# Block one's attention in pairs of heads, with the softmax sums added on GpSimd

### Which function is being tuned?

```python
def gqa_attention(q, k, v):            # q: 8 heads of 64, k and v: 2 heads of 64, 512 rows
    ...
    def one_block(qblk):
        sc = jnp.einsum('bqkgd,bskd->bkgqs', qblk, k).astype(jnp.float32) * scale
        p = jax.nn.softmax(sc, axis=-1).astype(v.dtype)
        return jnp.einsum('bkgqs,bskd->bqkgd', p, v)

for i in range(DEPTH):                 # DEPTH = 2
    h = rms_norm(x, attn_norm_g[i])
    proj = h @ w_in[i]
    q, k, v, u, vv = jnp.split(proj, split_at, axis=-1)
    ...                                # norms and rotary of q and k
    attn_o = gqa_attention(q, k, v)
    sg_o = spatial_gating(jax.nn.gelu(u), jax.nn.gelu(vv), sg_norm_g[i], sg_w[i], sg_b[i])
    merged = jnp.concatenate([rms_norm(attn_o, attn_out_g[i]), rms_norm(sg_o, sg_out_g[i])], axis=-1)
    x = x + merged @ w_o[i]
    ...                                # the feed-forward part
```

### Which lines change?

Two heads that share their keys and values now go together as a pair, so that there are four rounds in place of eight. The values are kept once, without columns of ones; for each tile of keys two products of 64 columns run, one for each head, each into its half of the partitions of one bank. GpSimd adds the exponentials of a pair's four key tiles, three additions of 128 x 1024 elements (two in the last pair), and a product of 64 columns of ones with what was added gives the softmax sums, again one half of the partitions for each head; in the last pair the fourth tile goes into that product by itself. Logarithm, exponential and scaling then run once for a pair on all 128 partitions. The exponentials of a pair use `probs` and the former place of the queries (`zq`), the additions that of `zk`, `zv`, `t1` and `t2`. Copies of the query halves (`qm`) get four places in place of two, the scores run five halves ahead, and the subtraction that gives the low part of the second key head moves to the projection. The columns of ones are no longer filled, and the values are copied by one instruction in place of four. The core of the diff:

```diff
-            klm = [sb(f"klm{e}", [P, SEQ], F32R, on=on) for e in range(2)]
+            klm = [sb(f"klm{g}", [P, SEQ], F32R, on=on) for g in range(NKV)]
             qab = sb("qab", [P, NQ, 2, SEQ], F32R, on=on)
-            vaug = sb("vaug", [P, NKV, 2, TB, P], on=on)
+            vturned = sb("vturned", [P, TB, P], on=on)
             probs = sb("probs", [P, TB, SEQ], on=on)
-            qm = sb("qm", [P, 2, TB, P], F32R, on=on)
+            qm = sb("qm", [P, 4, TB, P], F32R, on=on)
...
+        pair_probs = [t[:, 2 * i:2 * i + 2, :] for t in (probs, zq) for i in range(2)]
+        pair_sums = (zkv, t12)
+        SUM_BANK = (ACC[0], ACC[1], ACC[1], STAT[0])
...
-                    if h >= 2:
-                        pool.wait_ge(ST_ready.sem, ST_ready.at(L, (h - 1) * TB - 1))
-                    nc.gpsimd.tensor_copy(qm[r:r + 64, h % 2, :, :].rearrange("p b q -> p (b q)"), qab[r:r + 64, h // 2, h % 2, :])\
+                    if h >= 4:
+                        pool.wait_ge(ST_ready.sem, ST_ready.at(L, (h // 2 - 1) * 2 * TB - 1))
+                    nc.gpsimd.tensor_copy(qm[0:64, h % 4, :, :].rearrange("p b q -> p (b q)"), qab[r:r + 64, h // 2, h % 2, :])\
                         .then_inc(qm_ready.sem, 1)
+                def probs_sum(p, j):
+                    n = (p * TB + j + 1) * 2 + 1
+                    pool.wait_ge(P_ready.sem, P_ready.at(L, n))
+                    if j == 0 and p >= 2:
+                        pool.wait_ge(pair_summed.sem, pair_summed.at(L, p - 2))
+                    if (p, j) == (1, 0):
+                        pool.wait_ge(sg_ready.sem, sg_ready.at(L, NS - 1))
+                    if j > 0:
+                        pool.wait_ge(probs_added.sem, probs_added.at(L, 3 * p + j - 1))
+                    nc.gpsimd.tensor_tensor(pair_sums[p % 2][:], pair_probs[0] if j == 0 else pair_sums[p % 2][:], pair_probs[j + 1], ALU.add)\
+                        .then_inc(probs_added.sem, 1)
...
-                added_last = {4: (L, 3), 7: (L, NS + 1)}
                 if L > 0:
-                    added_last[0] = (L - 1, NS + 2)
-                for h in range(NH):
-                    if h in added_last:
-                        pool.wait_ge(osq_used.sem, osq_used.at(*added_last[h]))
+                    pool.wait_ge(osq_used.sem, osq_used.at(L - 1, NS + 2))
+                for h in range(4):
                     query_beside(h)
-                    if h in (3, 6, 7):
-                        pool.wait_ge(qm_ready.sem, qm_ready.at(L, h))
-                    for i in {3: (1, 2, 3), 6: (NS + 1,), 7: (NS + 2,)}.get(h, ()):
-                        mixer_added(i)
+                pool.wait_ge(qm_ready.sem, qm_ready.at(L, 3))
+                for p in range(NQ):
+                    probs_sum(p, 0)
+                    probs_sum(p, 1)
+                    if p == 3:
+                        pool.wait_ge(probs_added.sem, probs_added.at(L, 3 * p + 1))
+                        mixer_added(NS + 1)
+                        mixer_added(NS + 2)
+                        break
+                    probs_sum(p, 2)
+                    pool.wait_ge(probs_added.sem, probs_added.at(L, 3 * p + 2))
+                    if p < 2:
+                        query_beside(2 * p + 4)
+                        query_beside(2 * p + 5)
+                        pool.wait_ge(qm_ready.sem, qm_ready.at(L, 2 * p + 5))
+                    if p == 1:
+                        for i in (1, 2, 3):
+                            mixer_added(i)
+                        pool.wait_ge(osq_used.sem, osq_used.at(L, 3))
...
-                def probs_values(h, kt):
-                    pe.wait_ge(P_ready.sem, P_ready.at(L, h * TB + kt))
-                    if kt == 0 and h >= 2:
-                        pe.wait_ge(ao_ready.sem, ao_ready.at(L, h - 2))
-                    if kt == 0 and h < 2:
-                        pe.wait_ge(vvT_kept.sem, vvT_kept.at(L, NS - 2 + h))
-                    pe.matmul(ps[:, TRN[h % 2], :], vaug[:, h // GROUP, h % 2, kt, :], probs[:, kt, :],
-                              start=(kt == 0), stop=(kt == TB - 1)).then_inc(PV_done.sem, 1)
+                def probs_values(p, kt):
+                    pe.wait_ge(P_ready.sem, P_ready.at(L, (p * TB + kt) * 2 + 1))
+                    if kt == 0 and p >= 2:
+                        pe.wait_ge(ao_ready.sem, ao_ready.at(L, p - 2))
+                    if kt == 0 and p < 2:
+                        pe.wait_ge(vvT_kept.sem, vvT_kept.at(L, NS - 2 + p))
+                    g = 2 * p // GROUP
+                    for e in range(2):
+                        mm = pe.matmul(ps[64 * e:64 * e + 64, TRN[p % 2], :], vturned[:, kt, 64 * g:64 * g + 64], pair_probs[kt][:, e, :],
+                                       start=(kt == 0), stop=(kt == TB - 1))
+                    mm.then_inc(PV_done.sem, 1)
+                def sums_of_pair(p):
+                    last = p == NQ - 1
+                    pe.wait_ge(probs_added.sem, probs_added.at(L, 3 * p + (1 if last else 2)))
+                    if p == 0:
+                        pe.wait_ge(mix_used.sem, mix_used.at(L, 2))
+                    elif p == 1:
+                        pe.wait_ge(mix_used.sem, mix_used.at(L, 3))
+                    elif last:
+                        pe.wait_ge(S_used.sem, S_used.at(L, 2 * NH - 1))
+                    else:
+                        pe.wait_ge(rl_ready.sem, rl_ready.at(L, p - 1))
+                    for terms, start, stop in ((pair_sums[p % 2], True, not last), (pair_probs[TB - 1], False, True))[:1 + last]:
+                        for e in range(2):
+                            mm = pe.matmul(ps[64 * e:64 * e + 64, SUM_BANK[p], :], ones[:, 0:64], terms[:, e, :], start=start, stop=stop)
+                    mm.then_inc(pair_summed.sem, 1)
...
-                        pe.wait_ge(mix_used.sem, mix_used.at(L, NS - 1))
+                        pe.wait_ge(rl_ready.sem, rl_ready.at(L, 0))
...
+                scores(1, 0)
                 mix(0)
                 mix(1)
-                for h in range(NH):
-                    for b in range(2):
-                        if h + 1 < NH:
-                            scores(h + 1, b)
-                        scores_turned(h, 2 * b)
-                        scores_turned(h, 2 * b + 1)
-                        if b == 1:
-                            probs_values(h, 0)
-                            probs_values(h, 1)
-                        elif h >= 1:
-                            probs_values(h - 1, 2)
-                            probs_values(h - 1, 3)
-                        if h == 1 and b == 0:
-                            mix(2)
-                            mix(3)
-                        if h == 4 and b == 0:
+                scores(1, 1)
+                for p in range(NQ):
+                    for kt in range(TB):
+                        scores_turned(p, kt, 0)
+                        if p == 0 and kt == 0:
+                            scores(2, 0)
+                        scores_turned(p, kt, 1)
+                        ahead = 2 * TB // 2 * p + kt + 5
+                        if ahead < 2 * NH:
+                            scores(ahead // 2, ahead % 2)
+                        if kt == 1 and p >= 1:
+                            probs_values(p - 1, 2)
+                            probs_values(p - 1, 3)
+                            sums_of_pair(p - 1)
+                        if kt == 3:
+                            if p == 0:
+                                mix(2)
+                                mix(3)
+                            probs_values(p, 0)
+                            probs_values(p, 1)
+                        if p == 2 and kt == 1:
                             mixer_sum(NS - 1)
-                probs_values(NH - 1, 2)
-                probs_values(NH - 1, 3)
+                probs_values(NQ - 1, 2)
+                probs_values(NQ - 1, 3)
+                sums_of_pair(NQ - 1)
+                pe.wait_ge(rl_ready.sem, rl_ready.at(L, NQ - 2))
...
-                        act.wait_ge(vones_ready.sem, vones_ready.at(L, 0))
-                        for g in range(NKV):
-                            for r in range(2):
-                                ins = act.activation(vaug[:, g, r, :, 64 * r:64 * r + 64],
-                                                     ps[:, TRN[0], :].rearrange("q (k f) -> q k f", f=P)[:, :, 64 * g:64 * g + 64],
-                                                     ACT.Copy)
-                                if (g, r) == (NKV - 1, 1):
-                                    order.told(ins, vaug_ready, L, 0)
-                                else:
-                                    order.step(ins)
+                        order.told(act.activation(vturned[:].rearrange("q k f -> q (k f)"), ps[:, TRN[0], :], ACT.Copy), vaug_ready, L, 0)
...
-                def exponentials(h, kt):
-                    n = h * TB + kt
+                def exponentials(p, kt, e):
+                    n = (p * TB + kt) * 2 + e
```

(194 more changed lines are left out.)

### What did one profiled run look like?

How to read it: one execution, slowest core, us unless ns; L and a number is a source line. 1 busy time by engine, 2 the same in 40 slices (tenths; PEclk the granted TensorE clock), 3 DMA queues, 4 the chain that set the end, 5 groups by cost and what they waited for, 6 DMA issues and landing times.

```text
span 2515.4 us, 36459 instructions
## 1 busy us (share of the span) xinstructions
PE 2471.2 (98%) x12742; PEld 1978.6 (79%) x12752; DVE 1533.5 (61%) x2020; ACT 1129.3 (45%) x1667; POOL 176.7 (7%) x153
## 2 busy tenths in 40 slices
PE   8999999999999999999999999999999999999998
PEld 6768888887668888887778778888777787788886
DVE  6766755756666736747996554344479965543444
ACT  6654433436654424435585442232355864422323
POOL 2010000000000000000212010000102120200000
PEclk9999999999999999999999999999999999999999
DMA  4203332333113333333220223233231202232333
GB/s 138 76 26 92 93 108 88 99 97 89 59 43 92 106 94 92 103 98 99 58 69 11 67 84 112 83 97 96 80 84 52 75 11 67 84 106 86 100 96 96
DMA packets 384226, 207.92 MB, mean 83 GB/s; under 512 B 9754, under 2 KB 380260, under 8 KB 384116
## 3 DMA queue, kind: packets, MB, share of 16 engines
q1 hardware_dynamic: 381684, 203.39, 28.0%
q0 software_dynamic: 2144, 3.00, 0.5%
q10 hardware_dynamic: 288, 0.10, 0.0%
HBM read 205.21 MB, written 2.10 MB: 82 GB/s over the span
## 4 chain that ended last, share of the span: by engine, by line
PE 87%; DVE 7%; ACT 4%; issue 2%; POOL 1%; DMA 0%; DVEq 0%; ACTq 0%; POOLq 0%
PE ps L703 64%; PE ps L722 6%; PE ps L1006 2%; DVE wlo L2353 1%; DVE yc L2835 1%; ACT whi L1587 1%; PE ps L1330 1%; PE ps L1066 1%; PE ps L1068 1%; PE ps L1067 1%; PE ps L1451 1%; PE ps L1452 1%; PE ps L1453 1%; PE ps L813 1%; PE ps L962 1%
## 5 line engine op out<-in xcount | busy, mean ns | idle before, releaser
L1587 ACT ACTIVATE whi<-raw 128x1024 fp32r<-128x1024 f32 (+1 forms) x354 | 395.8, 1118 | 961.7 <-PE ps L703 820.9
L703 PE MATMUL ps<-h_hi,whi 128*128 128x512 f32 x1920 | 759.2, 395 | 0.0
L703 PE MATMUL ps<-h_lo,whi 128*128 128x512 f32 x1920 | 747.8, 389 | 0.0
L703 PE MATMUL ps<-h_hi,wlo 128*128 128x512 f32 x1920 | 513.3, 389 | 0.0
L2353 DVE TENSOR_TENSOR wlo<-raw,whi 128x1024 fp32r<-128x1024 f32 (+1 forms) x354 | 462.8, 1308 | 65.0 <-ACT whi L1587 64.1
L703 PEld LDWEIGHTS ps<-h_hi,whi 128*128 128x128 f32 x1920 | 360.4, 188 | 80.4 <-issue 3.4
L703 PEld LDWEIGHTS ps<-h_lo,whi 128*128 128x128 f32 x1920 | 360.6, 188 | 78.3 <-issue 4.3
L703 PEld LDWEIGHTS ps<-h_hi,wlo 128*128 128x128 f32 x1920 | 360.4, 188 | 74.8
L703 PE MATMUL ps<-a_hi,whi 128*128 128x512 f32 x592 | 230.3, 389 | 0.0
L703 PE MATMUL ps<-a_lo,whi 128*128 128x512 f32 x592 | 230.3, 389 | 0.0
L3168 DVE TENSOR_TENSOR cv<-ps,rstd 128x512 f32<-128x512 f32 x80 | 55.3, 692 | 228.6 <-PE ps L703 228.6
(11 more groups left out here) (447 smaller groups left out, 3380.1 us busy)
## 6 DMA issues: line engine op xcount, KB each, us to landing
raw<-in_w_up SPq DMA_DIRECT2D x128, 512.0 KB, 3.8
raw<-in_w_down SPq DMA_DIRECT2D x64, 704.0 KB, 4.6
raw<-in_w_in SPq DMA_DIRECT2D x82, 512.0 KB, 3.8
raw<-in_w_gate SPq DMA_DIRECT2D x40, 512.0 KB, 3.8
raw<-in_w_o SPq DMA_DIRECT2D x16, 512.0 KB, 3.6
raw<-in_w_out SPq DMA_DIRECT2D x16, 512.0 KB, 3.7
xs<-in_x SPq DMA_DIRECT2D x2, 1024.0 KB, 8.0
raw<-in_w_gate SPq DMA_DIRECT2D x8, 256.0 KB, 2.8
```

Of the source, the lines that this page charges most:

```text
L703: return pe.matmul(ps[:, ACC[s], :], w[s][:, k, :], r[:, k, :], start=start, stop=stop)
L1587: act.activation(whi[s][:, 0:kt, :], raw[s][:, 0:kt, :], ACT.Copy).then_inc(w_hi_ready.sem, 1)
```

### How fast was the old version?

| what | us |
|---|---|
| median of three runs | 2517.24 |
| lowest and highest | 2517.22, 2517.42 |
| profiled execution, its time | 2517.22 |
| its span in the trace | 2515.4 |
| TensorE (PE) busy in the span | 2471.2 (98%) |
| VectorE (DVE) busy | 1533.5 (61%) |
| ScalarE (ACT) busy | 1129.3 (45%) |
| GpSimd (POOL) busy | 176.7 (7%) |

### What was predicted before the run?

The prediction took TensorE to bound the attention: 7.7 us saved a layer, less 5 and 2.5 us of waits, leaves a few tenths a layer. It forecast 2515.5 us, 8 in 10 between 2507 and 2524.

### Did it help?

The edit cost 0.84% of the run time.

The kernel became slower: 2538.57 us (median of four, 2538.22 to 2539.24) against 2517.24 us, a ratio of 1.0084 with a 95% interval of 1.0072 to 1.0096. That is 21.3 us, and 2515.5 us had been forecast, with an upper bound of 2524.

A forecast was written before the change was run, and what follows sets the result against it.

The forecast's parts named there:

- 7.7 us of saved TensorE work: Attention, each layer: value products and new sums take TensorE 19.8 us in place of 27.5 us, saving 7.7 us.
- 7.5 us of new waits: Attention, each layer: TensorE idles 5 us in the first pair and waits 2.5 us in the third.
- TensorE sets the pace in the attention: Block one's attention, 112 to 162 us: TensorE busy 49.73 of 50 us, VectorE 38.51, GpSimd 9.20.
- Two half-width value products cost as much as one full-width one, and TensorE saves 7.7 us a layer: Attention values: column halves work side by side, so 16 pairs at some 0.86 us take 13.8 us, against 27.5.
- The first pair leaves TensorE idle for 5 us: First pair: no value product fills TensorE; row maxima of 1.23 us and multiplications of 0.45 us set the pace; 5 us idle.
- GpSimd's additions of 1024 columns take 2.6 us each: GpSimd in the attention: eleven additions, priced from 1.28 us for 512 columns, take 2.6 us each, 28 us a layer.
- The strongest way that the prediction named to a slower kernel: GpSimd additions beside busy VectorE take 3.2 us, not 2.6, delaying each layer 6 us: about 2528 us; chance of slower 0.19.
- The additions cost only GpSimd's time, and through it one wait of 2.5 us a layer: Attention: additions fill nearly the whole stage on GpSimd; TensorE loses about 2.5 us a layer to them, in the third pair.
- In the third pair TensorE waits 2.5 us for the mixer's square sum behind GpSimd's additions: Third pair: the mixer's square sum stands on GpSimd behind pair two's additions, so TensorE waits about 2.5 us.

### Why was the prediction wrong?

The change made the kernel 21.3 us slower (2538.57 against 2517.24 us). The causes are two, of about the same size: VectorE's row maxima lost the TensorE products that had covered them, and the new additions on GpSimd held up other work beside them. In the first layer's attention TensorE waited for the row maxima for 10.1 us, where it had been 0.6 us. Two experiments split the loss. With GpSimd's additions cut to 16 of 1024 columns the kernel took 2525.7 us, so the additions cost 12.9 us. With the row maxima shortened as well, to 64 of 512 columns, it took 2509.3 us, 16.4 us less, while the same shorter maxima in the kernel before brought 3.9 us (2513.7). The difference of the two, 12.5 us, is what the pairs lose by bare maxima once the additions are cut; shorter maxima beside full additions were not run, so the split holds in this order. With both taken away the pairs are 4.3 us faster than the kernel before with the same maxima. That 12.9 + 12.5 - 4.3 comes back to the loss follows from how the three are formed and confirms nothing.

The forecast set 7.7 us of saved TensorE work against 7.5 us of new waits in each layer. The two attentions came out 10.3 and 11.2 us longer, so with a saving of 7.7 us the waits were some 18 us a layer. (The terms leave 0.2 us a layer, about 2516.8 us; the forecast of 2515.5 us lies 1.3 us below its own sum.) The steps of the prediction, one by one:

- *TensorE sets the pace in the attention.* True of the kernel before, busy 49.73 of 50 us. It does not carry over: after the change TensorE is busy 12.54 of the 19 us up to the end of the first pair, and VectorE 16.51.
- *Two half-width value products cost as much as one full-width one, and TensorE saves 7.7 us a layer.* The mechanism was right: eight half-width instructions take about 1.8 us where 3.44 us were needed. With additions and maxima out of the way the kernel gained 4.3 us in two layers, where the saving is 15.4 us. The rest went into idle time that the forecast had put at nothing. With the additions cut and the maxima short, the four pairs of layer one last 11.3, 11.0, 11.4 and 14.2 us, of which their products, counted by their distance on the timeline, fill about 9.7, 10.1, 10.5 and 11.8 us (an estimate); in the last pair 1.5 us of the idle time are waits for the exponentials.
- *The first pair leaves TensorE idle for 5 us.* The mechanism was right and the size too small. With the additions cut, this pair takes 15.9 us for about 9.7 us of products (3.7 turned scores, 2.3 scores, 1.9 mixer, 1.8 values), so 6.2 us are idle; with them it takes 17.7 us, from 113.27 to 131.00, so 8.0 us are idle. The start, where two heads' maxima must now be there ahead of the second turned scores, had no term in the sum: the first turned scores begin at 113.3 us in place of 111.5.
- *GpSimd's additions of 1024 columns take 2.6 us each.* They take 2.4 to 2.8 us, so this price was right. The strongest way that the prediction named to a slower kernel, additions stretched to 3.2 us by a busy VectorE, did not happen; no run shows that figure.
- *The additions cost only GpSimd's time, and through it one wait of 2.5 us a layer.* This is the step that failed worst, and its first half stood unspoken under the sum: the additions cost 12.9 us in two layers where the sum had 5. It was VectorE that was stretched: the multiplication that builds the row-maximum operand has both inputs in SBUF, and beside an addition it stood still, 1149 ns in place of 455 on average, 9.7 us more in fourteen of them. The next maxima stand behind it, and TensorE behind them. Where the additions were cut to 16 columns it fell to 565 ns. The Trainium skill, "SBUF — State Buffer", section "Who interferes with whom", says that a VectorE instruction with two SBUF inputs contends with a GpSimd instruction that reads SBUF, while one with at most one SBUF input outside the two-port modes does not. The trace agrees: the maxima from PSUM take 1216 to 1226 ns in all 32 cases, beside additions or not.
- *In the third pair TensorE waits 2.5 us for the mixer's square sum behind GpSimd's additions.* The wait was there, and it was 1.6 us. That the third pair took 14.4 us, against 11.8 with the additions cut, is not this wait alone: TensorE waited longer for maxima there too.

Two further explanations were put to the test. TensorE's granted clock drops to 0.5 around 110 us, where it had stood idle for 2.2 us. With the mixer products moved into that gap the clock was full there, but it fell a few microseconds later and for longer, and the time did not move (2538.1 us). So that gap is not the cause, but the clock's share stays open. In the kernel after it was at 0.5 three times in the two attentions, 10.2 us in all, each time after or at the end of 1.8 to 2.2 us without a product; in the kernel before, and with additions cut and maxima short, it was 1.00 throughout both. Had TensorE had work all the while, half of that, 5.1 of the 21.3 us, would be the clock's: an estimate and an upper bound, which lies within the two shares above and not beside them.

And with each addition cut into four, the multiplications came down to 618 ns, but GpSimd fell behind, TensorE's wait for the mixer's square sum grew from 1.6 to 4.0 us, and the kernel took 2539.1 us. How much of the additions' 12.9 us is held-up VectorE and how much a late GpSimd is therefore not settled by an experiment. The waits of layer one point to VectorE for the larger part: with the additions cut to 16 columns, TensorE's wait for the maxima fell by 2.7 us and that for the multiplication by 1.8 us, against 1.6 us for the mixer's square sum.

### What carries over to other kernels?

When the engine that sets the pace gets less work, list what its work had been covering and count those chains with nothing on top; a row maximum of 1.23 us was nearly free under products of 1.72 us and bare without them. An idle GpSimd does not make work there free: look through VectorE's instructions at that moment for those with both inputs in SBUF, and at what already stands in GpSimd's queue. And when a hole in a timeline has a visible cause, such as the order at the start, move it once and look whether the hole closes or only moves.

### What did the hardware show beyond that?

A GpSimd addition holds a two-input VectorE instruction for as long as it has left to run: single `qm` multiplications took up to 2484 ns, where the shortest took 418. Between two additions one of them slips in, and the next one waits again: two beside two additions took 4.24 us. It goes both ways: with each addition cut into four, a quarter took 717 ns at the least and up to 1252 ns beside VectorE.

TensorE's granted clock was at 0.5, the lower of its two levels (1.2 and 2.4 GHz), from about 108.5 to 111.9 us; it fell near the end of 2.2 us without a product (106.45 to 108.65). The 32 mixer instructions, most of them at that level, took 2.96 us, where they took 1.97 us later at full clock.
